# The last block's low-rank products, shifted units and elementwise chain in another order beside the grouped heads

### What does this kernel compute?

```python
def second_block(x, ...):                       # S = 256 tokens, D = 1024
    hn = rms_norm(x, norm_mix)
    p_rwkv, p_pool, p_att, p_gate = split(hn @ w_in)
    p_rwkv = p_rwkv + mu_prev * (p_prev - p_rwkv) + mu_next * (p_next - p_rwkv)   # shifted tokens
    r, k, v, wd, ad, gd = split(p_rwkv)          # 4 + 4 + 4 + 1 + 1 + 1 chunks of 128 columns
    w_raw = w0 + tanh(wd) @ w2                   # low-rank product, two directions
    decay = exp(-exp(-softplus(-w_raw) - 0.5))
    a = sigmoid(a0 + ad @ a2)                    # low-rank product, two directions
    kk = k * k_k / max(norm(k * k_k), 1e-12)     # per head
    k_dir = k * (1 + (a - 1) * k_a)
    y_a = recurrence over tokens, both ways, of (r, decay, k_dir, v, kk, a)
    y_b = (window means of p_pool, windows 2, 4, 8, 16, minus p_pool) @ pool_w
    y_c = grouped attention: 8 heads of queries on 2 heads of keys, softmax
    x = x + (sum of sigmoid(p_gate) * (y @ w_branch) over the three branches) @ w_out
    return rms_norm(x + 16 experts(x), norm_final)
```

### What does the change do?

All the work stays; its order on the engines changes. The shifted chunks are dealt to the units in another order, with the pooling chunks in units 3 to 5. The decay low-rank products move ahead of unit 3 and the others behind it, ahead of the attention. Units beside the heads stand in steps 0, 1, 2, 4, 5 and 7 instead of 0, 1, 3, 4, 6 and 7. ScalarE's and VectorE's steps of the chain are listed earlier, the product of rates and inverse decays is taken out of the decayed keys, and the four pooling windows, which came after the attention, are spread over steps 2, 4, 5, 8 and 9.

```diff
-SHIFT_ORDER = (12, 13, 14, 4, 5, 6, 7, 0, 1, 2, 3, 8, 9, 10, 11, 15, 16, 17, 18)
-SHIFT_BESIDE = {0: 4, 1: 5, 3: 6, 4: 7, 6: 8, 7: 9}
+SHIFT_ORDER = (12, 13, 14, 4, 5, 6, 7, 15, 16, 17, 0, 18, 1, 2, 3, 8, 9, 10, 11)
+SHIFT_BESIDE = {0: 4, 1: 5, 2: 6, 4: 7, 5: 8, 7: 9}
...
+def near_chunks(j):
+
+    return [c for c in SHIFT_ORDER[2 * j:2 * j + 2] if c < 15]
...
     for j in range(3):
         shifted_unit(j)
     rows_to_columns_pe(p, pe, w, p.att, 5, "qk", 1)
-    p.mark["qk"] = p.dve_tiles.opened
-    shifted_unit(3)
-    pe.e.wait_ge(p.act_tiles.drained, p.act_tiles.opened)
-    pe.e.wait_ge(p.dve_tiles.drained, p.mark["qk"])
+    p.mark["qk"], p.mark["qk_act"] = p.dve_tiles.opened, p.act_tiles.opened
     p.gate_mm = 0
...
+    for e in range(2):
+        low_rank("w2", 12, e)
+    shifted_unit(3)
+    for e in range(2):
+        low_rank("a2", 13, e)
+    pe.e.wait_ge(p.act_tiles.drained, p.mark["qk_act"])
+    pe.e.wait_ge(p.dve_tiles.drained, p.mark["qk"])
+
     def beside_head(t):
-        if t == 1:
-            low_rank("w2", 12, 0)
-        if t == 3:
-            low_rank("a2", 13, 0)
         if t in SHIFT_BESIDE:
             shifted_unit(SHIFT_BESIDE[t])
-        if t == 1:
-            low_rank("w2", 12, 1)
         if t == 3:
             head_sums(p.kd, "head_inputs", 2)
-            low_rank("a2", 13, 1)
         if t == 8:
             pe.e.wait_ge(p.both_tiles.drained, p.both_tiles.opened)
         if t in (8, 9):
...
-        chunks = [c for c in SHIFT_ORDER[2 * j:2 * j + 2] if c < 15]
+        chunks = near_chunks(j)
+        if not chunks:
+            return
...
-    for j in range(3):
+    for j in range(2):
         shift_base(j)
-    rows_to_columns_evac(p, act, p.qk2, None, 5, True)
-    shift_base(3)
     act.e.wait_ge(p.dve_tiles.drained, p.mark["shift1"])
     act.e.activation(p.shifted[:, 12, :], p.shifted[:, 12, :], ACT.Tanh).then_inc(act.step(), 1)
     act.e.activation(p.shifted[:, 14, :], p.shifted[:, 14, :], ACT.Sigmoid).then_inc(act.event("head_inputs"), 1)
+    shift_base(2)
+    rows_to_columns_evac(p, act, p.qk2, None, 5, True)
...
+    for e in range(2):
+        low_rank_gains("w0", p.sig, e)
+    shift_base(3)
+    for e in range(2):
+        low_rank_gains("a0", p.iclr, e)
+
     def beside_head(t):
-        if t == 1:
-            low_rank_gains("w0", p.sig, 0)
-        if t == 3:
-            low_rank_gains("a0", p.iclr, 0)
-        if t in (0, 1, 3, 4):
+        if t in SHIFT_BESIDE:
             shift_base(SHIFT_BESIDE[t])
-        if t == 1:
-            low_rank_gains("w0", p.sig, 1)
-        if t == 3:
-            low_rank_gains("a0", p.iclr, 1)
-        if t == 5:
...
-        if t == 6:
-            act.e.wait_ge(p.sem("sums_ready"), 1)
...
         if t in (8, 9):
             gate_plain_act(p, act, t - 8)
     def after_head(t):
-        if t == 2:
+        if t == 0:
...
-        if t == 4:
+        if t == 1:
             act.e.wait_ge(p.act_tiles.drained, p.mark["a2"])
...
+        if t == 2:
+            act.e.wait_ge(p.sem("sums_ready"), 1)
+            act.e.activation(flat(p.inv_dec), flat(p.dec), ACT.Exp, scale=DECAY).then_inc(act.event("decays_ready"), 1)
+            act.e.wait_ge(p.sem("decays_ready"), 1)
...
+        if t == 4:
+            act.e.wait_ge(p.sem("norms_in"), 1)
+            act.e.activation(flat(p.kd), flat(p.kd), ACT.Ln).then_inc(act.step(), 1)
+            act.e.wait_ge(act.steps, act.n)
+            act.e.activation(flat(p.kd), flat(p.kd), ACT.Exp, scale=-0.5).then_inc(act.event("norms_out"), 1)
     attention_act(p, act, GQA_ITEMS, p.y_att, beside_head, 0, after_head)
...
-    def decayed_keys():
-        dve.e.wait_ge(dve.steps, dve.n)
+    def decayed_rates():
+        dve.e.wait_ge(p.sem("key_gains"), 1)
         dve.e.wait_ge(p.sem("decays_ready"), 1)
         for e in range(2):
             e_.tensor_tensor(p.iclr[:, e], p.iclr[:, e], p.inv_dec[:, e], ALU.mult).then_inc(dve.step(), 1)
+
+    def decayed_keys():
         dve.e.wait_ge(dve.steps, dve.n)
         for e in range(2):
             e_.tensor_tensor(p.inv_dec[:, e], p.inv_dec[:, e], k_of[e], ALU.mult).then_inc(dve.step(), 1)
 
+    def passed_queries():
+        dve.e.wait_ge(dve.steps, dve.n)
+        dve.e.wait_ge(p.sem("decays_ready"), 3)
+        for e in range(2):
+            e_.tensor_tensor(p.sig[:, e], p.sig[:, e], p.kk, ALU.mult).then_inc(dve.step(), 1)
+
     def decayed_queries():
...
+    def window(n):
+        w = 1 << n
+        lo = 8 - w
+        src, dst = p.zp[n % 2], p.zp[1 - n % 2]
+        dve.e.wait_ge(dve.steps, dve.n)
+        dve.e.wait_ge(p.dve_tiles.drained, p.mark["shift5"])
+        e_.tensor_tensor(dst[:, n:4, 0:272 - w], src[:, n:4, 0:272 - w], src[:, n:4, w:272], ALU.add).then_inc(dve.step(), 1)
+        if n == 0:
+            e_.tensor_copy(p.pooled, src[:, :, 8:8 + S]).then_inc(dve.step(), 1)
+        dve.e.wait_ge(dve.steps, dve.n)
+        e_.tensor_tensor(p.zp_mean[:, n, :], dst[:, n, lo:lo + S], p.c("pool_cnt", 4, S)[:, n, :], ALU.mult).then_inc(dve.step(), 1)
+
+    def pooled():
+        dve.e.wait_ge(dve.steps, dve.n)
         e_.tensor_tensor(p.pooled, p.zp_mean, p.pooled, ALU.subtract).then_inc(dve.event("recurrence_in"), 1)
 
...
     rows_to_columns_evac(p, dve, p.qk2, None, 5, False)
+    decay_sums()
+    sums_before()
     shift_rest(3)
+
     def beside_head(t):
-        if t == 3:
-            sums_before()
         if t in SHIFT_BESIDE:
             shift_rest(SHIFT_BESIDE[t])
         if t == 2:
-            decay_sums()
+            keys_by_direction()
+            window(0)
         if t == 3:
             clamp_norms()
+        if t == 4:
+            decayed_rates()
+            window(1)
         if t == 5:
-            keys_by_direction()
-        if t == 6:
+            decayed_keys()
+            window(2)
+        if t == 7:
             keys_normed()
-        if t == 7:
-            decayed_keys()
         if t == 8:
+            passed_queries()
             decayed_queries()
+            window(3)
         if t == 9:
             key_sum()
+            pooled()
     attention_dve(p, dve, GQA_ITEMS, beside_head)
-    windows()
```

More of the change, by code:

```diff
@@ L3133, in low_rank_gains @@
                     ins.then_inc(act.step(), 1)
-    def beside_head(t):
-        if t == 1:
-            low_rank_gains("w0", p.sig, 0)
-        if t == 3:
-            low_rank_gains("a0", p.iclr, 0)
-        if t in (0, 1, 3, 4):
-            shift_base(SHIFT_BESIDE[t])
-        if t == 1:
-            low_rank_gains("w0", p.sig, 1)
-        if t == 3:
-            low_rank_gains("a0", p.iclr, 1)
-        if t == 5:
[L3147 to L3150, removed]
-        if t == 6:
-            act.e.wait_ge(p.sem("sums_ready"), 1)
[L3153 to L3156, removed]
+    for e in range(2):
[3 more added lines that the diff above has]
+        low_rank_gains("a0", p.iclr, e)
+    def beside_head(t):
+        if t in SHIFT_BESIDE:
+            shift_base(SHIFT_BESIDE[t])
         if t in (8, 9):
@@ L3179, in after_head @@
                         ins.then_inc(act.step(), 1)
+        if t == 2:
+            act.e.wait_ge(p.sem("sums_ready"), 1)
+            act.e.activation(flat(p.inv_dec), flat(p.dec), ACT.Exp, scale=DECAY).then_inc(act.event("decays_ready"), 1)
+            act.e.wait_ge(p.sem("decays_ready"), 1)
+            act.e.activation(flat(p.dec), flat(p.dec), ACT.Exp, scale=-DECAY).then_inc(act.event("decays_ready"), 1)
+            act.e.activation(flat(p.sig), flat(p.sig), ACT.Exp, scale=-DECAY).then_inc(act.event("decays_ready"), 1)
+        if t == 4:
[3 more added lines that the diff above has]
+            act.e.activation(flat(p.kd), flat(p.kd), ACT.Exp, scale=-0.5).then_inc(act.event("norms_out"), 1)
     attention_act(p, act, GQA_ITEMS, p.y_att, beside_head, 0, after_head)
@@ L3335, in shift_rest @@
         if near:
-            dve.e.wait_ge(p.sem("shift_based"), j + 1)
+            dve.e.wait_ge(p.sem("shift_based"), sum(bool(near_chunks(i)) for i in range(j + 1)))
         if wide:
@@ L3400, in decayed_keys @@
             e_.tensor_tensor(p.inv_dec[:, e], p.inv_dec[:, e], k_of[e], ALU.mult).then_inc(dve.step(), 1)
+    def passed_queries():
[3 more added lines that the diff above has]
+            e_.tensor_tensor(p.sig[:, e], p.sig[:, e], p.kk, ALU.mult).then_inc(dve.step(), 1)
     def decayed_queries():
-        dve.e.wait_ge(p.sem("decays_ready"), 3)
         gt = shaped(p.gt, 2, 4, NCH)
@@ L3407, in decayed_queries @@
             e_.tensor_copy(gt[:, e], g[:, :, :, CH - 1] if e == 0 else g[:, :, ::-1, 0]).then_inc(dve.step(), 1)
-        for e in range(2):
-            e_.tensor_tensor(p.sig[:, e], p.sig[:, e], p.kk, ALU.mult).then_inc(dve.step(), 1)
         dve.e.wait_ge(dve.steps, dve.n)
```

### What does the profiler show before the change?

How to read it: one execution, slowest core, us unless ns; L and a number is a source line. 1 busy time by engine, 2 the same in 40 slices (tenths; PEclk the granted TensorE clock), 3 DMA queues, 4 the chain that set the end, 5 groups by cost and what they waited for, 6 DMA issues and landing times.

```text
span 1744.7 us, 26463 instructions
## 1 busy us (share of the span) xinstructions
PE 1563.5 (90%) x10938; PEld 1089.4 (62%) x10938; DVE 841.3 (48%) x1699; ACT 377.0 (22%) x952; POOL 2.2 (0%) x6
## 2 busy tenths in 40 slices
PE   9999999999999999999999999999999756656656
PEld 5877878884488786888647778999854212112111
DVE  6676567665577765665646578564522000000001
ACT  4362131110225422311102571111211000000001
POOL 0000000000000000000000000000000000000000
PEclk9999999999999999999999999999999878778777
DMA  9324335344542252543544332221898999999997
GB/s 394 129 74 161 129 118 213 148 190 169 199 175 97 80 187 72 186 188 150 193 175 145 103 114 76 74 75 51 336 390 354 427 425 424 426 423 425 423 421 317
DMA packets 50051, 386.37 MB, mean 221 GB/s; under 512 B 5649, under 2 KB 6161, under 8 KB 10385
## 3 DMA queue, kind: packets, MB, share of 16 engines
q1 hardware_dynamic: 47952, 375.16, 54.5%
q10 hardware_dynamic: 1984, 9.57, 1.4%
HBM read 383.65 MB, written 1.05 MB: 220 GB/s over the span
## 4 chain that ended last, share of the span: by engine, by line
PE 73%; DMA 19%; DVE 3%; ACT 2%; SPq 1%; issue 1%; DVEq 0%; ACTq 0%
PE ps L239 53%; DMA arena<-in_stream 9%; DMA par<-in_stream 7%; PE ps L2383 3%; PE ps L1122 2%; PE ps L1611 2%; DMA const<-in_stream 2%; DMA ring<-in_stream 2%; PE ps L243 1%; PE ps L1221 1%; PE ps L771 1%; PE ps L1254 1%; PE ps L1280 1%; SPq L3817 1%; PE ps L1712 0%
## 5 line engine op out<-in xcount | busy, mean ns | idle before, releaser
L239 PE MATMUL ps<-arena 128*128 128x256 f32 (+4 forms) x2364 | 525.0, 481 | 80.7 <-DMA arena<-in_stream 69.6
L239 PEld LDWEIGHTS ps<-arena 128*128 128x128 f32 (+1 forms) x2364 | 308.9, 172 | 261.1 <-issue 119.4
L239 PE MATMUL ps<-ring,arena 128*128 128x256 f32 (+5 forms) x1172 | 326.2, 517 | 42.4 <-DMA ring<-in_stream 36.0
L239 PEld LDWEIGHTS ps<-ring,arena 128*128 128x128 f32 (+1 forms) x1172 | 178.9, 176 | 163.8 <-issue 80.7
L239 PE MATMUL ps<-arena,ring 128*128 128x256 f32 (+1 forms) x1140 | 235.1, 353 | 0.0
L239 PEld LDWEIGHTS ps<-arena,ring 128*128 128x128 f32 x1140 | 191.0, 191 | 29.2 <-issue 9.9
L3064 DVE TENSOR_TENSOR arena<-arena,ps 128x512 f32<-128x512 f32 x8 | 5.5, 689 | 302.2 <-PE ps L2842 302.2
L2842 PE MATMUL ps<-arena 128*32 128x512 f32 x218 | 133.0, 740 | 0.0
L1169 ACT ACTIVATE arena<-arena,small 128x256 f32<-128x256 f32 x112 | 55.7, 498 | 67.0 <-DVE small L1156 50.6
L239 PE MATMUL ps<-arena,spare 128*128 128x128 f32 x510 | 65.5, 278 | 0.0
L239 PEld LDWEIGHTS ps<-arena,spare 128*128 128x128 f32 x510 | 60.4, 192 | 0.7
(11 more groups left out here) (476 smaller groups left out, 2018.1 us busy)
## 6 DMA issues: line engine op xcount, KB each, us to landing
ring<-in_stream SPq DMA_DIRECT2D x131, 1024.0 KB, 4.9
arena<-in_stream SPq DMA_DIRECT2D x111, 1024.0 KB, 15.5
arena<-in_stream SPq DMA_DIRECT2D x24, 2048.0 KB, 36.6
ring<-in_stream SPq DMA_DIRECT2D x12, 2048.0 KB, 31.8
spare<-in_stream SPq DMA_DIRECT2D x5, 2048.0 KB, 39.4
par<-in_stream SPq DMA_DIRECT2D x8, 1024.0 KB, 38.5
const<-in_stream SPq DMA_DIRECT2D x8, 1024.0 KB, 38.8
spare<-in_stream SPq DMA_DIRECT2D x6, 1024.0 KB, 8.5
```

Of the source, the lines that this page charges most:

```text
L239: ins = self.pe.e.matmul(out, lhsT, rhs, start=start, stop=stop)
```

### How fast was the old version?

| what | value |
|---|---|
| median of 3 executions | 1745.63 us (1744.16 to 1746.74) |
| the profiled execution | 1746.53 us |
| its span in the profile | 1744.7 us |
| TensorE matmul busy | 1563.5 us (90%) |
| VectorE busy / ScalarE busy | 841.3 us (48%) / 377.0 us (22%) |
| chain that ended last | TensorE 73%, DMA 19%, VectorE 3%, ScalarE 2% |
| DMA rate from 1308 us to the last slice but one (slices of 43.6 us) | 354 to 427 GB/s |
| DMA rate between 1134 and 1221 us, in the recurrence | 75 and 51 GB/s |
| first scores of the attention / first product of the recurrence | 975.03 us / 1058.24 us |
| a shifted unit: 30 + 2 matmul instructions | 6.74 + 0.59 us, overlapping by 0.16 |
| base of a unit on ScalarE, two chunks | 0.84 us |
| low-rank product alone, 8 instructions | 1.92 to 1.99 us |
| copy of the pooling input / mean of one window | 0.68 us / 0.43 us |
| last pooling sum ends | 1059.84 us |

### Faster or slower?

About level: a run takes 0.4% more time than it did.

The changed kernel takes 1753.88 us (median, 1751.43 to 1754.57) against 1745.63 us before; the ratio is 1.004, with a 95% interval of 1.0028 to 1.0052. It is slower, outside the predicted range.

What follows compares the result with a forecast made beforehand. It took a chain of mostly TensorE work, broken by waits, as the bound, with VectorE deciding when score banks are free. Added 9.1 us against 7 removed, less 0.5, plus 0.2: 1 to 2 us later, 1746.8 us, range 1742.5 to 1749.5.

Steps and rivals of the forecast that it cites:

- The mechanism: Step 3 without a shifted unit; its score-bank copy stands behind keys and first pooling window on VectorE, so TensorE waits 5.1 us.
- a wait of 5.1 us: Before the scores after step 3: TensorE waits 5.1 us for the bank that VectorE copies in step 3.
- 2.6 us on the later steps: Steps 5 to 7: decayed keys and a window ahead of the softmax the next transpose needs, about 2.6 us added.
- 0.7 us each: First low-rank product waits 0.7 us for banks; last values wait 0.7 us as before.
- Sum 9.1 us: Total of waits forecast for the changed order, 9.1 us, set against some 7 us removed.
- the old kernel's slow unit: One shifted unit of 7.99 us where later ones run 6.74, counted among the some 7 us removed.
- a loss of 0.2 us: Low-rank products lose a little overlap with score products, about 0.2 us added.
- the forecast of 1 to 2 us: Whole kernel 1 to 2 us later, handed on whole because the expert loads wait for the recurrence's end.
- the old kernel's losses, some 7 us: Old order's idles of 1.51, 1.50 and 1.76 us, slow unit and smaller gaps removed, some 7 us.
- The credit for the pooling sums: Before the recurrence: pooling sums leave that space, where TensorE already had work; credited 0.5 us.
- The loss of the stage is handed on: After the recurrence starts: the 1 to 2 us delay is passed on whole, as expert loads wait for the recurrence's end.

### Why was the prediction wrong?

**The main cause.** The change lists VectorE's part of the chain sooner, in front of softmax work that TensorE needs next. The attention goes in steps, one head's softmax in each: in step 2 the keys and a pooling window in front of the copy that frees a score bank, in step 5 the decayed keys and a window in front of the softmax whose probabilities are turned in step 7. TensorE waits 5.57 and 2.76 us for them, and its granted clock is down to 0.50 by the end of each wait. Moving just these two groups of VectorE's work behind the softmax, with all else as changed, took the kernel from 1753.88 to 1743.70 us, under the 1745.63 to 1746.81 us measured for the kernel before. Moving only the first group gave 1745.37 us, only the second 1747.64 us.

**TensorE's new order has its part.** With VectorE's list left as changed and only the six shifted units beside the heads put back in their old steps, the kernel took 1746.79 us. A wait of 5.10 us for a score bank and a slow stretch of 2.5 us were still there, two steps later, but the wait of 2.76 us was covered by a unit. So VectorE's order makes the waits, and the place of the units decides which of them TensorE sees; the loss of the change comes from both together.

**The mechanism was right and its waits nearly so.** The prediction saw that step 3 has no shifted unit on TensorE any more, and that the copy of the score bank would come behind keys and window: a wait of 5.1 us, measured 5.57. It put 2.6 us on the later steps, measured 0.43 + 2.76 (the last releaser of the 2.76 us was a bank copy on ScalarE, which stood behind a head's exponentials that VectorE had held up), and 0.7 us each on the first low-rank products (0.80) and the last values (0.74). Sum 9.1 us, measured 10.3.

**The step that failed: the slow stretches were counted on one side only.** The prediction took the old kernel's slow unit (7.99 us where others take 6.74) as a gain of 1.25 us, and put no slow unit behind the new, longer waits. The trace after has two slow pieces: scores and a unit in 10.7 us for 8.2, and a transpose with the first gate unit (a unit of the gate's columns) in 9.2 for 7.5, together 4.1 us. The granted clock was 0.76 over the first of them and 0.50, the lower level, for its first 4 us; over the transpose it was 0.50. The old kernel's slow pieces come to 1.7 us: 1.25 in the unit, where the granted clock was 0.61 over the first 3.3 us, and 0.4 in the low-rank product ahead of it. The Trainium skill, TensorE: Matmul & The Clock Gate, Part 1, names two states of this clock, 1.2 GHz when idle and 2.4 GHz when busy; the trace agrees, with 0.50 and 1.00.

**The sum again.** Waits 10.3 for 6.1 us (+4.2), slow stretches 4.1 for 1.7 us (+2.4); of the 6.6 us together, 5.75 are seen in the stretch from the third shifted unit to the recurrence. The other 0.8 us went the other way, in small pieces over many instructions; some 0.1 us of it is in the low-rank products and the scores that run together with them, which was forecast as a loss of 0.2 us. Set against the forecast of 1 to 2 us: the slow stretches that it left out are 4.1 us, its waits were 1.2 us short, and what it took off as the old kernel's losses, some 7 us, measured 7.8.

**The credit for the pooling sums was empty.** The prediction gave 0.5 us for VectorE being free at the start of the recurrence. From its first product to the first branch products it took 169.9 us before and after. TensorE had other work there, as the prediction itself said.

**What was right behind it.** The loss of the stage is handed on: from the recurrence's first product to the end it is 686.5 us before and 687.2 us after, within the 684.9 to 687.7 us of all eight traces.

**Low-rank products ahead of the attention are not the cause.** They stayed there in every variant; four of the six took a time that can't be told from the kernel before, one took less, and one, with the keys alone moved, 0.2% more. What these products cost by themselves was not tried. Nor are the spread pooling sums by themselves: with all four back behind the attention the kernel took 1746.61 us, but with the sums left spread and only the keys moved it took 1749.71 us, and with keys and first window moved 1745.37 us. What counts for the wait is how much work of either kind stands ahead of the copy: it was 3.18 us with the sums put back and 3.17 us with the keys moved. The rest of the difference between those two is the second wait, 1.53 against 2.76 us, and the slow stretches, none against 3.3 us.

**What stays open.** The medians differ by 8.25 us and the stage by 5.75. In the two profiled executions another 1.6 us arises at the very start, long before the change acts:

```profile
10.43 4.73 PE L239 MATMUL ps<-ring,arena 128*128 128x416 f32 x8 [1.98 <-issue]
```

In the kernel before these eight products took 3.03 us. They took 4.73 us in the trace with the units put back too and 3.03 us in the five others. From 12.0 to 13.5 us the granted clock was 0.50 in both slow traces and 1.00 in the kernel before, although nothing that the change moves has run by then; so this looks like chance of the single execution. The remaining 0.7 us lies behind the recurrence's first product. The interval of the ratio, 4.9 to 9.1 us, holds 5.75, and with 5.75 us alone the time would be 1751.4 us, still above the range that ended at 1749.5.

### What carries over to other kernels?

When a chain is listed sooner on an engine that also frees banks for TensorE, read its program order back from each copy that TensorE waits for. Work that stands ahead of the copy once the bank is full adds to the wait, unless TensorE has a unit of work to cover it. Put chain work behind the copies, not in front: the same operations in the same changed kernel gave 1753.88 us in front and 1743.70 us behind. And price a wait of TensorE with a slow stretch behind it as a term with two outcomes: here 5.57 us cost another 2.4 us, and in another order 3.18 us cost none.

### What did the runs show of the hardware that was not expected?

The length of the wait alone doesn't tell whether the clock falls. Waits of 3.17 and 3.18 us before the same scores were followed by a unit of 8.28 us in one kernel (keys alone moved) and of 6.74 us in the other (pooling put back). A wait of 2.03 us before the same values was followed by half clock with only the first group moved (1.97 us for 8 instructions) and by full clock with both moved (1.08 us). The kernels differ in when the wait falls and in what TensorE did before; what of it decides was not tried. A part may be chance of the execution: the first eight products of the run, ahead of all that the change moves, ran partly at 0.50 in two of the eight traces and not in the six others.

VectorE kept to its program order with a full bank in front of it: the scores of heads 2 and 3 were written by 1001.46 us, and the second bank was copied at 1015.89 us, behind 4.8 us of keys and window that could stand a step later (with them moved the kernel took 1745.37 us). The Trainium skill, TensorE: Matmul & The Clock Gate, in the table at its head, calls VectorE's queue strictly first in, first out; the trace agrees.
